# One block for four stages: halved first loads and a written order of steps for every engine

## The chip, the cores and the metric

The kernel is one launch on the 8 cores of one Trainium2 chip. The time is device microseconds of the slowest core. In a core TensorE (PE) multiplies, VectorE (DVE), ScalarE (ACT) and GpSimd (POOL) work elementwise, and SyncE (SP) issues the transfers. Every engine takes its own instructions in the order in which the program gave them; semaphores set the order between engines.

## The reference

One layer with two token mixers on the same normalised input, for a prompt of 2048 rows and 8 sequences of 8 new rows each:

```python
h = rms_norm(x, norm_g)
z = h @ w_in
q_r, k_r, v_r, g_r, c_q, c_kv, k_pe, g_m, mg_r, mg_m = jnp.split(z, _in_split_points(), axis=-1)
...
ret_o, ret_state = ret_mixer(q_r, k_r, v_r)
ret_o = head_rms(ret_o).reshape(B, S, RET_WIDTH).astype(x.dtype) * jax.nn.silu(g_r)
p_ret = ret_o @ w_br_ret
c_q = rms_norm(c_q, q_norm_g)
q = (c_q @ w_uq).reshape(B, S, MLA_HEADS, MLA_NOPE + MLA_ROPE)
...
c_kv = rms_norm(c_kv, kv_norm_g)
mla_o = mla_mixer(q_nope, q_pe, c_kv, k_pe, w_uk, w_uv) * jax.nn.silu(g_m)
p_mla = mla_o @ w_br_mla
merged = jax.nn.sigmoid(mg_r) * p_ret + jax.nn.sigmoid(mg_m) * p_mla
y = x + merged @ w_out
```

The first mixer is retention (rotary q and k, fixed decays, a running state), the second latent attention (low-rank q, a shared latent of 256 for keys and values, causal softmax; the new rows also attend to 4096 cached rows through a page table). Outputs are y, the new latents, rotated keys and states.

## The kernel before

Every core owns two of the sixteen 128-row tiles of the prompt and one of the 8 sequences. All numbers are float32; most operands are split into a rounded high part (ACT) and the rest as a low part (DVE, now and then POOL), and a product takes three matmuls, `hi*hi`, `lo*hi`, `hi*lo`, which the helper at lines 122 to 124 issues. So between PE's arrival and its data there is nearly always the pair "ACT high, DVE low".

**Stage 1** (`front`) projects x for all 16 tiles and the own sequence. It runs over a list of units, each the product of one tile with one slice of `w_in`: KU (retention keys, 512 columns), VU (values, 512), CU (latent and rotary key, 288), and units of the core's own rows. A unit has 24 matmuls. x and the weights come in with SP loads of 512 KB: `f_x` (x turned, scaled by `f_gain_t` on DVE at line 675, high part on ACT at 535, low part on DVE at 652) and `f_raw` (four pieces of a slice, high at 547, low at 680; the piece number stands in `w.0` to `w.3`). Behind unit n each engine handles the eviction of unit n-1. On PE that is `kt` (turning the rotated keys, line 920), `state` (adding a tile to the state, 909 and 910) and `ct` (turning the normalised latent `f_cn` and key `f_ke`, 932 and 933); on ACT and DVE one step `unit.n`. The last units are 62 (KU of the sequence), 63 (CU of the last tile), 64 (CU of the sequence) and 65 (VU of the sequence). After unit 63 the latent is normalised on DVE (755 to 775) and turned by `ct.64`; then DVE splits `f_pt` and `f_ct`, builds the state's output (`state_behind`, 808 to 814), normalises the sequence's latent (755 to 775 again) and makes the low parts of the sequence's values and turned keys (743, 748). SP stores latents and keys as they come. From unit 62's eviction on it also issues stage 2's loads.

Stage 1 is a block of its own. It ends with SP's waits for its stores, a clearing of its semaphores and a barrier of all engines (lines 198 and 80):

```python
sp.wait_ge(ct_st, 64 * TILES)
sp.wait_ge(out_st[1], 32)
```

**Stages 2 to 4** share one block. Stage 2 (`middle`) does the core's own retention and the sequence's attention over the cache. Its steps have short names: `ra` (retention scores), `snew` (the sequence's new state), `qsum` and `qbc` (norm of the low-rank q), `gm` (a gate slice), `gs` (that slice's weights split on ACT line 1160, DVE line 1296), `uq` (weights of the q expansion split, 1160 and 1291), `csq` (squares on ACT), `rm` (masking the scores, with a low part on POOL, 1124). Four hand-written lists, one an engine, set the order. Stage 3 (`attend`) is the prompt's attention: 12 blocks of 4 parts with steps `score` (a maximum on DVE, 1874 and 1876, then `t_nm` at 1882), `exp` (ACT 1824), `turn` (turned probabilities, high on ACT 1804, low on DVE 1850), `value`, `out`, `fold`, and for every three blocks `sum`, `norm`, `split`. Its order is one list `STEPS` that a loop makes and that all engines walk. Stage 4 (`merge`) makes the branch projections (`branch.d`: the first half of its 24 matmuls reads `n_ro`, retention's output, the second half `n_ao`, attention's), gates (`sig`, 2132), weights (`whi` 2128, `wlo` 2169) and y, also from one generated list.

```python
t.wait_ge(before["cleared"], 1)
t.wait_ge(before["mergel"], 1)
t.wait_ge(before["drained"], third.splits)
```

These waits stand in front of PE's stage 4, so `branch.0` begins after the last `split`.

Of the kernel before, what the change touches and what calls it, by code (L numbers as in the profile page):

```python
# [24 lines left out]
P = 128  # L25
# [74 lines left out]

class Parts:
# [29 lines left out]
def front(nc, T, M, E):  # L131
# [66 lines left out]
    with ExitStack() as ctx:  # L198
        A = T["at"]
        sb, ps, sem, _ = kit(nc, ctx, A["handed"])  # L200

        wa = [[sb(f"f_w{kind}{x}", [P, NKT, m], F32R, A["pages"] + x * 4 * NKT * RW if kind == KU else None) for x in range(2)]
              for kind, m in ((KU, RW), (VU, RW), (CU, CW))]
        wb = [sb(f"f_wb{x}", [P, NKT, P], F32R) for x in range(2)]
        xr, gain = sb("f_x", [P, 2, D_MODEL], F32, A["x"]), sb("f_gain", [P, D_MODEL], F32, A["gain"])
        xo = [sb(f"f_xo{x}", [P, NKT, TOK], F32R, made=E["xo"][x]) for x in range(2)]
        xt = [sb(f"f_xt{x}", [P, 2, NKT, P], F32R, A["early"] + x * 8 * NKT * P) for x in range(2)]
        ss, ms, rstd = sb("f_ss", [P, TILES + 1]), sb("f_ms", [P, TILES + 1]), sb("f_rstd", [P, TILES + 1])
        gain_t = sb("f_gain_t", [P, NKT])
# [36 lines left out]
        def order(e):  # L246
            return SCAN.index(e)
# [2267 lines left out]
```

## Time and profile before

| | |
|---|---|
| runs | 704.80, 706.69, 706.81 us; median 706.69 |
| the profiled execution | 700.06 us, span of its slowest core (5) 697.9 |
| spans of the cores | 687.4 to 697.9 us |
| mean granted TensorE clock of the cores | 0.963 to 0.978 |
| PE busy on core 5 | 640.6 us, 92% of the span |
| DVE, ACT, POOL busy | 60%, 44%, 15% |

Times in rows are microseconds from the start of core 5's span. "Idle before" is how long the engine had nothing running before that instruction; the name behind the arrow is what released it. The clock is granted as a share of full speed: 1.00 is 2.4 GHz, 0.50 is 1.2 GHz, and a number between is a mean over a stretch.

### The profile page before, as it was taken

How to read it: one execution, taken by the hardware profiler on the slowest of the kernel's cores; microseconds unless marked ns; L12 is line 12 of the kernel's file. 1: busy time of each engine (PE TensorE's matmuls, PEld its weight loads, DVE VectorE, ACT ScalarE, POOL GpSimd, SP SyncE). 2: the span in 40 equal slices, each digit the busy share in tenths (PEclk: the TensorE clock that was granted, in tenths of full speed). 3: DMA queues.
4: the chain of work that ended last, by engine and by line, in shares of the span. 5: the costliest groups of instructions: out<-in, count | busy, mean ns of one | idle time of the engine just before them, and what ended most of it. 6: DMA issues, size and time to landing. Idle time of an engine off the chain costs nothing. (4 is left out here: it accounts for less than half of the span.)

```text
span 697.9 us, 10731 instructions; the slowest of 8 cores (687.4 to 697.9 us)
## 1 busy us (share of the span) xinstructions
PE 640.6 (92%) x3923; PEld 557.8 (80%) x3923; DVE 415.8 (60%) x844; ACT 310.1 (44%) x619; POOL 103.2 (15%) x151
## 2 busy tenths in 40 slices
PE   2999999999999999998799899997899999988995
PEld 1878788989999889885599887885788798877963
DVE  4554666565544543223384769776478776875944
ACT  4523443344242332111235357853477746775622
POOL 0123222222112121121122323020000000010000
PEclk9999999999999999999688899999999999998998
DMA  8782334533445411315522355239200000695001
GB/s 247 212 278 86 115 88 144 146 100 110 121 114 161 123 40 33 93 58 142 186 77 77 111 178 196 77 111 255 63 1 0 1 2 0 201 286 193 22 0 63
DMA packets 44068, 78.66 MB, mean 113 GB/s; under 512 B 7744, under 2 KB 27600, under 8 KB 43376
## 3 DMA queue, kind: packets, MB, share of 16 engines
q1 hardware_dynamic: 43296, 73.25, 36.1%
q0 software_dynamic: 720, 4.72, 2.0%
q8 instruction: 32, 0.52, 0.3%
q14 instruction: 20, 0.16, 0.1%
HBM read 68.08 MB, written 9.87 MB: 112 GB/s over the span
## 5 line engine op out<-in xcount | busy, mean ns | idle before, releaser
L122 PE MATMUL f_bank<-f_w,f_xt 128*128 128x512 f32 (+1 forms) x336 | 122.9, 366 | 14.6 <-DVE f_w L680 14.6
L123 PE MATMUL f_bank<-f_w,f_xt 128*128 128x512 f32 (+1 forms) x336 | 120.9, 360 | 0.0
L124 PE MATMUL f_bank<-f_w,f_xt 128*128 128x512 f32 (+1 forms) x336 | 120.8, 360 | 0.0
L122 PEld LDWEIGHTS f_bank<-f_w,f_xt 128*128 128x128 f32 x336 | 63.5, 189 | 23.8 <-issue 14.7
L124 PEld LDWEIGHTS f_bank<-f_w,f_xt 128*128 128x128 f32 x336 | 63.4, 189 | 9.3
L123 PEld LDWEIGHTS f_bank<-f_w,f_xt 128*128 128x128 f32 x336 | 63.6, 189 | 8.4
L578 ACT ACTIVATE m_kw_hi<-f_kr 128x512 fp32r<-128x512 f32 (+2 forms) x20 | 11.0, 565 | 90.0 <-POOL f_kr L482 83.3
L1824 ACT ACTIVATE t_prob<-bank,t_nm 128x512 f32<-128x512 f32 x48 | 32.9, 694 | 29.4 <-DVE t_nm L1882 29.3
L732 DVE TENSOR_TENSOR m_kw_lo<-f_kr,m_kw_hi 128x512 fp32r<-128x512 f32 (+1 forms) x16 | 11.1, 691 | 53.2 <-ACT m_kw_hi L578 53.2
L1850 DVE TENSOR_TENSOR t_pt<-bank,t_pt 128x512 fp32r<-128x512 f32 x48 | 33.0, 687 | 13.7 <-ACT t_pt L1804 13.2
L122 PE MATMUL bank<-e_xo,e_gw_hi 128*128 128x264 f32 x128 | 38.5, 301 | 0.0
L123 PE MATMUL bank<-e_xo,e_gw_hi 128*128 128x264 f32 x128 | 37.5, 293 | 0.0
L124 PE MATMUL bank<-e_xo,e_gw_lo 128*128 128x264 f32 x128 | 37.3, 291 | 0.0
L122 PE MATMUL f_bank<-e_xo,f_wb 128*128 128x264 f32 x120 | 34.2, 285 | 0.0
L123 PE MATMUL f_bank<-e_xo,f_wb 128*128 128x264 f32 x120 | 34.1, 284 | 0.0
L124 PE MATMUL f_bank<-e_xo,f_wb 128*128 128x264 f32 x120 | 34.0, 283 | 0.0
L612 ACT ACTIVATE f_pt<-f_bank 32x128 fp32r<-32x128 f32 x16 | 4.3, 267 | 66.3 <-PE f_bank L933 62.8
L1973 PE MATMUL bank<-t_pt,t_v 128*128 128x256 f32 x192 | 31.7, 288 | 1.0 <-ACT t_o L1804 1.0
L1959 PE MATMUL bank<-m_ident,t_prob 128*128 128x128 f32 x192 | 28.9, 273 | 3.1 <-ACT t_prob L1824 2.9
L1973 PEld LDWEIGHTS bank<-t_pt,t_v 128*128 128x128 f32 x192 | 28.0, 189 | 4.0 <-issue 1.2
L1804 ACT ACTIVATE t_pt<-bank 128x512 fp32r<-128x512 f32 x48 | 28.9, 601 | 3.6 <-PE bank L1959 3.0
L477 POOL TENSOR_TENSOR f_kr<-f_kr,m_ks 128x512 f32<-128x512 f32 (+1 forms) x17 | 21.9, 1287 | 55.2 <-DVE m_ks L724 55.2
(423 smaller groups left out, 1755.0 us busy)
## 6 DMA issues: line engine op xcount, KB each, us to landing
f_raw<-in_w_in SPq DMA_DIRECT2D x23, 512.0 KB, 7.1
e_gw_raw<-in_w_in SPq DMA_DIRECT2D x16, 512.0 KB, 4.1
f_x<-in_x_turned SPq DMA_DIRECT2D x14, 512.0 KB, 5.4
f_rows<-in_x_all SPq DMA_DIRECT2D x14, 512.0 KB, 6.4
between_CT<-f_ct SPq DMA_DIRECT2D x32, 128.0 KB, 4.4
e_ct<-between_CT SPq DMA_DIRECT2D x8, 512.0 KB, 10.8
e_w<-in_w_branch SPq DMA_DIRECT2D x8, 512.0 KB, 7.6
e_wo<-in_w_out SPq DMA_DIRECT2D x1, 4096.0 KB, 20.9
```

The source lines that it names most:

```text
L122: pe.matmul(out, lh, rh, start=start, stop=False)
L123: pe.matmul(out, lh, rl, start=False, stop=False)
L124: return pe.matmul(out, ll, rh, start=False, stop=stop)
L477: g.tensor_tensor(kr[0:r], kr[0:r], ks[0:r], ALU.add).then_inc(S["kadd"], 1)
L578: i = a.activation(kw[0][0:r, c], kr[0:r, c], ACT.Copy, scale=far)
L612: a.activation(pt[0][:], bk[0:ROPE, 7, KL:KL + P], ACT.Copy).then_inc(S["cth"], 1)
L732: v.tensor_tensor(kw[1][0:r], kr[0:r], kw[0][0:r].bitcast(F32), ALU.subtract).then_inc(S["klo"], 1)
L1804: a_.activation(out, src, ACT.Copy).then_inc(S[name], 1)
L1824: a_.activation(prob[:, u % 2, b], bk[:, b], ACT.Exp, bias=nm[:, u % 2, e:e + 1], accum_out=total[:, u // PER, u % PER, b:b + 1]).then_inc ...
L1850: v.tensor_tensor(out, src, hi.bitcast(F32), ALU.subtract).then_inc(S[name], 1)
L1959: i = t.transpose(bk[:, bank(s), j * P:(j + 1) * P], prob[:, u % 2, b, j * P:(j + 1) * P], ident[:])
L1973: i = t.matmul(bk[:, VALUES, n * 2 * P:(n + 1) * 2 * P], vv[:, k, (2 * a + e) % HALF], pt[b][:, j].rearrange("p x q -> p (x q)"), start=k ...
```

## The change

Stage 1 is put into the block of the other three. Its semaphores are waited for by stage 2 directly, and POOL clears them in a step of stage 2 (`2:clear.0`), on which some thirty later steps wait. Stages 1 and 2 share the accumulation memory (`f_bank` becomes `bank`). In short:

```diff
-    with ExitStack() as ctx:
-        sb, ps, sem, _ = kit(nc, ctx, A["handed"])
+    sb, ps, sem, taken = kit(nc, None, A["handed"])
...
-        block = ctx.enter_context(nc.Block())
+    block = stage = Parts()
...
-            sp.wait_ge(ct_st, 64 * TILES)
-            sp.wait_ge(out_st[1], 32)
```

New waits in stage 2: POOL's first step (`ready`, the constants that `qsum` multiplies by) waits for the sequence's turned keys (`ktl`), for all projections and for the latents' stores (`ct_st`); ACT's `csq` waits for `ktl` and for two stored latents; PE's `ra.0` for the state's output and two turned tiles, `snew` for `ktl`:

```diff
+                g.wait_ge(first.S["ktl"], OT + 1)
+                g.wait_ge(first.S["proj"], first.units)
+                g.wait_ge(first.ct_st, 64 * TILES)
...
+                a.wait_ge(first.S["ktl"], OT + 1)
+                a.wait_ge(T["stored"]["latents1"], 32)
...
+                if i == 0:
+                    t.wait_ge(first.S["kvt"], 5)
+                    t.wait_ge(first.S["ktl"], OT)
...
+                t.wait_ge(first.S["ktl"], OT + 1)
```

The first load of x is cut in two of 256 KB, the gain goes ahead of it, and the second tile's x moves behind the four pieces of weights. Unit 0 starts on the first half:

```diff
-            load_x(0)
-            load_w(0)
-            load_w(1)
-            load_x(1)
-            for i in range(2, RING):
+        load_first(0)
+        load_w(0)
+        load_first(1)
+        for i in range(1, RING):
...
+        load_x(1)
```

Every engine now walks a list of its own through all four stages (`TENSOR`, `SCALAR`, `VECTOR`, `GPSIMD`; `plan` cuts it into runs of one stage). PE's passage from stage 1 to 2 reads:

```diff
+1:project.62 1:state.64 1:project.63 1:kt.62 1:project.64 1:project.65 1:ct.64 1:kt.65 2:ra.0 2:snew.0 2:ra.1 2:qsum.0 2:qbc.0 2:gm.0 2:ra.2 2:da.0 2:ra.3
```

Before, it was `62 kt.62 63 64 state.64 ct.64 65 kt.65`, the barrier, then `ra.0 ra.1 qsum snew qbc gm.0`.

DVE at that place, before: the split latent (779), the state's output (808 to 814), the sequence's latent (755 to 775), its values and keys (743, 748), then the barrier's branch.

```order
L779 TENSOR_TENSOR f_ct_147<-f_bank,f_ct_146 128x256
L808 TENSOR_TENSOR m_ks<-m_s_56 128x512
L811 TENSOR_TENSOR m_ks<-m_ks,f_bank 128x512 x2
L814 TENSOR_SCALAR m_ks<-m_ks 128x128 x4
L755 TENSOR_SCALAR f_cst<-f_csum 8x1
L763 SCALAR_TENSOR_TENSOR f_ka<-f_bank,f_cp 8x32
L765 SCALAR_TENSOR_TENSOR f_kb<-f_bank,f_cp 8x16 x2
L771 TENSOR_TENSOR m_ke<-f_ka,f_kb 8x32
L775 SCALAR_TENSOR_TENSOR m_cn<-f_bank,f_crs,f_kvg 8x256
L743 SCALAR_TENSOR_TENSOR m_vo<-f_bank,m_vo 8x4x128
L748 TENSOR_TENSOR m_kt_lo<-f_bank,m_kt_hi 128x4x8
L198 UNCONDITIONAL_BRANCH
```

After (lines 20 or more higher: 800, then 829 to 835, 776 to 796, 764), the split of `uq` (1329) stands ahead of the state's output, and that of the first gate slice (1334) ahead of the sequence's values and keys.

```order
L800 TENSOR_TENSOR f_ct_147<-bank,f_ct_146 128x256
L1329 TENSOR_TENSOR d_uq_lo<-e_uq_raw,d_uq_hi 128x768
L829 TENSOR_TENSOR m_ks<-m_s_56 128x512
L832 TENSOR_TENSOR m_ks<-m_ks,bank 128x512 x2
L835 TENSOR_SCALAR m_ks<-m_ks 128x128 x4
L776 TENSOR_SCALAR f_cst<-f_csum 8x1
L784 SCALAR_TENSOR_TENSOR f_ka<-bank,f_cp 8x32
L786 SCALAR_TENSOR_TENSOR f_kb<-bank,f_cp 8x16 x2
L792 TENSOR_TENSOR m_ke<-f_ka,f_kb 8x32
L796 SCALAR_TENSOR_TENSOR m_cn<-bank,f_crs,f_kvg 8x256
L1334 TENSOR_TENSOR e_gw_lo<-e_gw_raw_105,e_gw_hi 128x1024
L764 SCALAR_TENSOR_TENSOR m_vo<-bank,m_vo 8x4x128
```

Two splits of stage 2 moved from behind the barrier to ahead of the keys `ktl`.

DVE in stage 3, from the second turned part of one block to the maximum `t_nm` of the next, before (1850 is a turned part, 1876 and 1874 the parts of the maximum):

```order
L1850 TENSOR_TENSOR t_pt_4140<-bank,t_pt_4140 128x4x128
L1876 TENSOR_REDUCE t_mx<-bank 128x1
L1850 TENSOR_TENSOR t_pt_4141<-bank,t_pt_4141 128x4x128
L1874 ISA bank,t_mx<-bank,t_hide 128x512
L1874 ISA t_mx 128x1
L1874 ISA bank,t_mx<-bank,t_hide 128x512
L1874 ISA t_mx 128x1
L1882 TENSOR_REDUCE t_nm<-t_mx 128x1
L1850 TENSOR_TENSOR t_pt_4142<-bank,t_pt_4142 128x4x128
```

After (1908, 1936, 1934, 1942 are the same lines):

```order
L1936 TENSOR_REDUCE t_mx<-bank 128x1
L1908 TENSOR_TENSOR t_pt_215<-bank,t_pt_215 128x4x128
L1934 ISA bank,t_mx<-bank,t_hide 128x512
L1934 ISA t_mx 128x1
L1934 ISA bank,t_mx<-bank,t_hide 128x512
L1934 ISA t_mx 128x1
L1942 TENSOR_REDUCE t_nm<-t_mx 128x1
L1908 TENSOR_TENSOR t_pt_216<-bank,t_pt_216 128x4x128
```

One turned part moved from ahead of the maximum to behind it. PE, ACT and other blocks have changes of this kind in stages 2 and 3.

ACT from stage 3 to stage 4, before (1804 `n_ao_hi` is the last `split`, 2128 `whi`, 2132 `sig`):

```order
L1804 ACTIVATE t_o<-bank 128x256
L1843 ACT_TABLE_LOAD
L1843 ACTIVATE t_nm<-t_nm 128x1
L1804 ACTIVATE n_ao_hi<-t_aof 128x256
L2128 ACTIVATE y_w_hi<-e_w_94 128x1024
L2132 ACTIVATE e_z<-e_z 128x1056
L2128 ACTIVATE y_w_hi<-e_w_95 128x1024
```

After (1862, 2192, 2196):

```order
L1862 ACTIVATE t_o<-bank 128x256
L2192 ACTIVATE y_w_hi<-e_w_94 128x1024
L2196 ACT_TABLE_LOAD
L2196 ACTIVATE e_z<-e_z 128x1056
L1901 ACTIVATE t_nm<-t_nm 128x1
L1862 ACTIVATE n_ao_hi<-t_aof 128x256
L2192 ACTIVATE y_w_hi<-e_w_95 128x1024
```

The last `split` moved behind `whi.1` and `sig.0`; DVE's list has `wlo.1` ahead of its part too, and `sum.3` ahead of `fold.10`. On PE the three waits stand in front of `branch.0`, the third only in front of its second half:

```diff
-        t.wait_ge(before["drained"], third.splits)
...
+                    if d == 0 and b:
+                        t.wait_ge(before["drained"], third.splits)
```

## Rows read from the trace of the kernel before

**Rows 1.** The page: busy time of each engine, and one of its costliest groups.

```profile
PE 640.6 (92%) x3923; PEld 557.8 (80%) x3923; DVE 415.8 (60%) x844; ACT 310.1 (44%) x619; POOL 103.2 (15%) x151
...
L1850 DVE TENSOR_TENSOR t_pt<-bank,t_pt 128x512 fp32r<-128x512 f32 x48 | 33.0, 687 | 13.7 <-ACT t_pt L1804 13.2
```

**Rows 2.** What PE waits for, whole span: total, times, longest.

```profile
PE bank L122 <- DMA e_ct<-between_CT: 4.3, 4, 2.6
...
PE bank L122 <- POOL d_a_lo L1124: 0.8, 1, 0.8
```

**Rows 3.** Timeline of the start: start, duration, instruction, idle before and releaser.

```profile
13.45 0.77 PE L122 MATMUL f_bank<-f_w,f_xt 128*128 128x512 f32 x1 [13.45 <-DVE f_w L680]
...
13.46 1.06 ACT L547 ACTIVATE f_w<-f_raw 128x1024 fp32r<-128x1024 f32 x1 [0.72 <-DMA f_raw<-in_w_in]
...
14.36 1.22 DVE L675 TENSOR_TENSOR f_x<-f_x,f_gain_t 128x1024 f32<-128x1024 f32 x1
...
19.25 0.19 PEld L122 LDWEIGHTS f_bank<-f_w,f_xt 128*128 128x128 f32 x1 [0.43 <-DVE f_w L680]
...
33.84 0.47 PE L122 MATMUL f_bank<-f_w,f_xt 128*128 128x512 f32 x1 [1.10 <-DVE f_w L680]
```

**Rows 4.** Timeline from the end of stage 1 to stage 2.

```profile
330.51 0.66 PE L932 MATMUL f_bank<-m_ident,f_cn 128*128 128x128 f32 x2 [2.97 <-DVE f_cn L775]
...
334.81 0.49 DVE L814 TENSOR_SCALAR m_ks<-m_ks 128x128 f32<-128x128 f32 x3
...
336.26 0.47 DVE L775 SCALAR_TENSOR_TENSOR m_cn<-f_bank,f_crs,f_kvg 8x256 f32<-8x256 f32 x1 [0.44 <-POOL f_crs L490]
...
338.12 0.41 PE L920 MATMUL f_bank<-m_ident,f_kr 8*128 8x8 f32 x4
...
338.85 0.68 DVE L743 SCALAR_TENSOR_TENSOR m_vo<-f_bank,m_vo 8x512 fp32r<-8x512 f32 x1 [2.12 <-ACT m_vo L596]
...
342.60 0.55 PE L122 MATMUL bank<-m_qr_hi,m_kt_hi 128*128 128x256 f32 x1 [4.06 <-PEq L80]
...
343.67 1.22 DVE L1296 TENSOR_TENSOR e_gw_lo<-e_gw_raw,e_gw_hi 128x1024 fp32r<-128x1024 f32 x1 [4.04 <-ACT e_gw_hi L1160]
...
345.30 2.78 PE L1473 MATMUL bank<-d_ones,d_osq 128*128 128x2 f32 x18
...
350.01 0.80 PE L1497 MATMUL bank<-d_qdg,d_ones 128*128 128x256 f32 x1
...
351.59 0.94 DVE L1291 TENSOR_TENSOR d_uq_lo<-e_uq_raw,d_uq_hi 128x768 fp32r<-128x768 f32 x1
```

**Rows 5.** Busy time by engine, granted clock, DMA share, GB/s, by stretch.

```profile
317.82:319.68 1.86, 1.86 (x10) 0.77 (x9) 0.69 (x1) 0.60 (x1) 0.00 (x0) 1.00 0.00 0
...
330.00:340.00 10.00, 8.03 (x31) 3.19 (x31) 5.40 (x18) 1.55 (x6) 0.72 (x2) 0.83 0.86 282
...
340.00:350.00 10.00, 7.40 (x38) 7.17 (x38) 2.06 (x6) 3.49 (x4) 1.98 (x8) 0.54 0.31 85
```

**Rows 6.** Waits of PE in stage 3: total, times, longest.

```profile
PE bank L1959 <- ACT t_prob L1824: 2.9, 3, 1.1
...
PE bank L122 <- DVE t_pt L1850: 2.1, 4, 0.9
...
PE bank L1973 <- ACT t_o L1804: 1.0, 1, 1.0
```

**Rows 7.** Timeline from stage 3 to stage 4.

```profile
625.61 0.59 DVE L1891 TENSOR_TENSOR t_aof<-bank,t_gm 64x128 f32<-64x128 f32 x2
...
626.76 2.00 DVE L1907 TENSOR_TENSOR t_dg<-m_ident,t_rinv 128x512 f32<-128x512 f32 x1
...
628.91 1.10 PE L1988 MATMUL bank<-t_dg,t_ones 128*128 128x512 f32 x2 [1.14 <-DVE t_dg L1907]
...
631.96 0.56 PE L122 MATMUL bank<-n_ro_hi,e_w_hi 128*128 128x264 f32 x1 [1.95 <-DVE n_ao_lo L1916]
...
632.21 1.07 ACT L2132 ACTIVATE e_z<-e_z 128x1056 f32<-128x1056 f32 x1
```

More of the change, by code:

```diff
@@ new lines, in front @@
+    raw = [sb(f"f_raw{i}", [P, NKT * P], F32, p) for i, p in enumerate((A["raw"], A["raw"] + 4 * NKT * P, A["kt_hi"], A["kt_lo"]))]
+    rows_of = sb("f_rows", [P, D_MODEL], F32, A["s0"] + 8 * RH * RD)
+    grown, before = sb("f_grown", [P, RH, RD], F32, A["vo"] + 8 * RH * RD), sb("f_before", [P, 2, LOW])
+    names = ("sq mean rs scaled turned xhi xlo whi wlo proj cqs t1 t2 kadd kmul khi klo vhi vlo csq cst crs cn ka ke "
+             "state wlow scale crr ctt cth ctl ktt kth ktl swp rsin radd qhi qlo sig zg s0h s0l send half kvt idx").split()
@@ L1046, in middle @@
     names = ("ready si_h si_l csq qsum qst qrs qdg qbc cqn cqh cql uqh uql ra am ah al da ad adh adl snew snew_v ro oe doe osq dod "
-             "rsum hm1 hm hrp hr dg rbc os1 roh rol head qn q1 qadd qh ql_ qd ql qlh qll qph qp2 "
-             "turn lth ltl score low sa new lnh lnl nlow nsa nhid nm exp rinv prob prh prl nph npl "
-             "nath natl natp nnh nnl value upk oc fold ol up ao aoh aol ghi glo gate ge").split()
-    S = {x: sem("d_" + x) for x in names}
+             "rsum hm1 hm hrp hr dg os1 head qn q1 qadd qh ql_ qd ghi glo gate ge").split()
+    later = ("turn lth ltl score low sa new lnh lnl nlow nsa nhid nm exp rinv prob prh prl nph npl nath natl nnh nnl value upk oc ol "
+             "up ao aoh aol ql qlh qll qph qp2 rbc roh rol").split()
+    S = {x: sem("d_" + x) for x in [*names, "passed"]}
     came = E["sem"]
@@ L1054, in middle @@
     zg_st = [sem(f"d_zg_st{u}") for u in range(2)]
+    n_early = len(taken)
+    for x in first.taken:
+        nc.release_semaphore(x)
+    S |= {x: sem("d_" + x) for x in later}
     st_out = T["stored"]["state_s"]
@@ L2328, in program, with plan @@
     M, N, E = persistent(nc, T["at"]), handed_on(nc, T["at"]), ahead(nc, T["at"])
-    front(nc, T, M, E)
-    rear(nc, T, M, N, E)
+    stages_of(nc, T, M, N, E)
     nc.clear_and_free_semaphores([*T["stored"].values(), *E["sem"].values()])
     nc.all_engine_barrier()
-def rear(nc, T, M, N, E):
+def plan(order):
+    runs = []
+    for word in order.split():
+        stage, step = word.split(":")
+        name, *numbers = step.split(".")
+        if not runs or runs[-1][0] != int(stage):
+            runs.append((int(stage), []))
+        runs[-1][1].append((name, *map(int, numbers)))
+    return runs
@@ new lines @@
+2:gm.1 2:head.0 2:ro.0 2:ro.1 2:head.1 2:gm.2 2:head.2 2:ro.2 2:ro.3 2:gm.3 2:do.0 2:head.3 2:head.4 2:gm.4 2:rsum.0 2:head.5 2:head.6 2:gm.5 2:head.7 2:rbc.0
+2:gm.6 2:turn.0 2:ql.0 2:turn.1 2:gm.7 2:score.0 2:new.0 2:gm.8 2:turn.2 2:score.1 2:turn.3 2:score.2 2:gm.9 2:turn.4 2:score.3 2:turn.5 2:score.4 2:gm.10
+2:turn.6 2:score.5 2:turn.7 2:score.6 2:score.7 2:gm.11 2:prob.0 2:gm.12 2:value.0 2:prob.1 2:prob.2 2:value.1 2:gm.13 2:value.2 2:value.3 2:prob.3 2:own.0
+2:gm.14 2:value.4 2:gm.15 2:value.5 2:last.0 2:value.6 2:value.7 2:up.0 3:keys.0.0 3:values.0.0 3:keys.0.1 3:values.0.1 3:keys.0.2 3:values.0.2 3:keys.0.3
@@ L2343, in rear @@
         fourth = merge(nc, T, M, N, E, third)
+        stages = {1: first, 2: second, 3: third, 4: fourth}
         block = ctx.enter_context(nc.Block())
```

1616 lines of the change are left out of this document (869 added, 747 removed).

## The prediction

> **What bounds the kernel now.** I read the page first: PE is busy for 640.6 of 697.9 us, and no other engine is near it [rows 1]. So the time is PE's work, at the clock it is granted, plus the places where PE stands still: some 57 us, of which 13.45 are the start [rows 3] and about 8 the end. The view of PE's waits says which places these are, and the timeline of each says what the wait ended on. The largest that the change touches: two at the passage from stage 1 to 2 (2.97 for the normalised latent, 4.06 for the barrier) [rows 4], about 6 us in pieces of at most 1.1 in stage 3 [rows 6], and 1.14 and 1.95 before stage 4 [rows 7]. 4.3 us are waits for latents that the other cores stored, on transfers whose loads the change issues in the same order [rows 2]; that region I leave out of the sum. The third view is the clock. Between 330 and 350 it was 0.83 and then 0.54 on average [rows 5], so PE's work there is dearer than elsewhere: half of what runs at 1.2 GHz would be saved at 2.4.
>
> **The change, part by part.** *Start.* PE waits until 13.45 for the first low part of weights [rows 3]. With halves and the gain in front it can begin several microseconds earlier, but not finish earlier. The fourth quarter of unit 0 waited for `w.3` until 19.25 [rows 3]. Loads land in the order asked for. The third piece of weights landed at 13.46 (the ACT row there waited for it), the fourth one 512 KB load later, about 15.3 (an estimate: 512 KB at the 282 GB/s of the fullest stretch in [rows 5] are 1.9). Now the second tile's x is last, so it lands at about 15.3, and DVE's list has `gain.1 x.1` ahead of `w.3`: 15.3 + 1.22 (gain) + 1.06 (ACT high) + 1.22 (low) + 1.22 (`w.3` low) = 20.0, with 1.22 and 1.06 from the rows at 14.36 and 13.46. So unit 0 ends 0.8 later than before. That is covered: PE stood 1.10 us before 33.84 for the weights of the next slice [rows 3], whose chain begins with the squares of the row load behind the last CU weights and is not moved. What is left of the 1.10 still waits. I take 0. Bounds: -1.0 (if that chain slips with DVE's late `w.3`) and +1.1 (if the whole wait goes).
>
> Against the halves the Trainium skill (DMA: Bandwidth & Descriptors, section Bandwidth) speaks: it wants transfers of 1 MiB or more and lists 138 GB/s for 64 KB against 341 GB/s for 1 MB. An estimate from that page's two durations (0.95 and 6.15 us, 256 KB in between at about 2.0) makes two halves some 0.5 us longer than one load of 512 KB. By it the start would be 0.5 worse, still inside the 1.10, and the sum the same. No row shows a 256 KB load among its like.
>
> *Passage from stage 1 to 2.* Removed: the barrier's wait of 4.06, the wait of 2.97 before `ct.64`, because units 64 and 65 now run ahead of it, and with that the idleness that took the clock down in unit 65. That unit ran from 331.0 to 338.1, 7.1 us [rows 4]; at full clock it is 24 steps of 0.233 (8 of the same shape issued in 1.86 us; the row's ten count the two still running at its start [rows 5]), 5.6. So PE would finish unit 65 at 338.1 - 2.97 - 0.5 (`ct.64` itself) - 1.5 = 333.1 instead of 338.1. But what comes next hangs on DVE, and DVE's list has got longer. From `ct.64` on PE to the end of the state's output the trace has 330.51 to 335.30, 4.8 us, and to the end of the sequence's latent (336.73) another 1.4 [rows 4]. In between now stand the split of `uq`, 0.94, and that of the first gate slice, 1.22; then come the values and the keys, 0.7. From a `ct.64` at 333.1: 4.8 + 0.9 + 1.4 + 1.2 + 0.7 = 9.0, so `ktl` is there at 342.1. `snew`, second in PE's queue, waits for it, and with it `ra.1`, `qsum` and all behind. Then 8 steps of `snew` and 6 of `ra.1`, all of 256 columns and still at 1.2 GHz (0.213 each, 3.0 together; the 12 of `ra` took 2.7 from 342.60 to 345.30), `qsum` 2.8, and 1.9 from its end to `qbc` (348.08 to 350.01): 349.8 against 350.01 [rows 4]. Gain 0.2. The barrier's 4.06 and the 2.97 turn into waits before `kt.65`, `ra.0` and `snew`. Two further waits are nearly as late: POOL's `ready` and ACT's `csq` want stored latents, and `qsum` wants both. The stores hang on `ct.64`, and had landed when the barrier let go at 342.60, since SP waits for them ahead of it; with `ct.64` 2.6 later they are there by 345.2 at the latest, where `qsum` needs them at 345.1. Bounds: +3.7 (half of the 7.4 us between 342.60 and 350.01 if the clock stays at 1.0 there) and -2 (stores that land 3 us later than I think).
>
> *Stage 2.* The one PE wait that the lists attack is that for the low part of masked scores, 0.8 [rows 2]: ACT's `rm.1` stands three places earlier. I take +0.8. Heads are taken up earlier on ACT too, but `rbc` still waits for the last head. Bounds -1.2 and +2: one gate split (1.22) more, or fewer, ahead of a step that PE waits for.
>
> *Stage 3.* Three PE waits are for the first exponentials of a block, 2.9 together [rows 6]; the exponentials read `t_nm`, the last maximum of the block. The new DVE order takes one turned part (1850, 0.69 on average [rows 1]) from ahead of that maximum. So each of the three loses about 0.7, some 2.0, and the wait of 1.0 for `t_o` about half, 0.5. I take +2.5. Bounds: +4.5 (three quarters of the 6.0 in the rows) and -2 (the same 0.69 now late for `value` in three places).
>
> *Stage 3 to 4.* `sum.3` ahead of `fold.10` starts the diagonal (2.00) 0.59 earlier, the length of the fold rows in front of it [rows 7], so `norm.3` on PE too. Then `branch.0`'s first half needs only retention's output and starts right behind `norm.3`: the 1.95 goes. Its 12 matmuls of 264 columns take 2.6 us even at 1.2 GHz (0.22 each). In that time the second half must become ready. The normalisation on DVE and the split on ACT and DVE took the 1.95 between `norm.3` and `branch.0`; `wlo.1`, a split of the size that took 1.22 [rows 4], now stands between them on DVE, and about 0.4 of it passes while ACT makes its part: 2.7 to 2.8. ACT is free by then: `whi.1` and `sig.0` (1.07 [rows 7], the first of the same shape) follow the last `out` and fill the time in which it idled. So the second half is late by 0.1 to 0.2 at most, which I neglect. +1.95 + 0.59, and 0.45 for a clock that falls less: 3.0. Bounds +4.5 (no low clock) and +1 (the ACT work comes late by 1.5).
>
> Sum: 0 + 0.2 + 0.8 + 2.5 + 3.0 = 6.5. The profiled execution took 700.06, so 693.6 on its scale. The runs' median, 706.69, is 1.0095 times that execution: **700.1 us**.
>
> **Rivals.** *The barrier's whole price comes back* (14 in 100). If DVE and ACT are not late, the passage gives 4.06 + 2.97 + 1.5 = 8.5 in place of 0.2; sum 14.8, time 691.8. For it: DVE was busy for only 5.4 and 2.1 of the two 10 us around the passage [rows 5]. Against it: the chain above is one of latency, in which each link is a row.
>
> *Half clock over the passage* (8 in 100). PE now stops four times for 1 to 3 us there, where it stopped twice. The rows show that the clock was down after both longer stops [rows 5]. If it falls already in unit 65, that unit takes 24 x 0.43 = 10.3 instead of 5.6, `ct.64` and all behind it are 4.7 late; sum 1.8, time 704.9. The Trainium skill says the same of a matmul loop that waits for data between bursts: every burst begins cold (TensorE: Matmul & The Clock Gate, section HAM oscillation). The trace agrees for waits of 2.97 and 4.06; ahead of unit 65 there is now none.
>
> *The new orders are worth nothing* (16 in 100). Stages 2 and 3 give 0, the passage 0, only the halved wait of `branch.0` its 1.95: 698.1, or 704.7. PE's pieces of wait in stage 3 are short and change places easily.
>
> *Slower: turned parts come late in stage 3* (9 in 100). A score ahead of a turned part puts that part 0.69 later, and `value` waits for it: PE already stood four times, 2.1 in all, for line 1850 [rows 6]. With one such wait in each of the 12 blocks, 8.3 us, and the 2.5 not gained, the sum is -4.3: 711.0. It decides from about 6 blocks on (4.1 us), where the other terms are eaten up. Against it: 48 such parts cost PE only those 2.1 so far, and its own list was moved along, with scores and keys between a turn and the `value` that reads it.
>
> *The change does little of what it says* is the forecast's own term for the passage, where the barrier becomes waits of the same length.
>
> **How the numbers follow.** My forecast, with 698 to 703 as its own range, has 46 in 100; 7 more are for two or three good bounds at once, about 695. The range has to hold the rival of the returned barrier and those near 705: 690 to 707 leaves out the slower case and half of what lies above. Differences under 0.3% (2.1 us) can't be told from none here. Faster: 14 + 7 + 45 of the forecast + 5 of the worthless orders + 4 of the clock, 0.75. Same: 1 + 8 + 3 = 0.12. The rest, 3 + 1 + 9, is 0.13.
>
> **What would show it.** PE's first matmul before 10 us, and one at about 20 with a wait behind the fourth piece; 33.8 unmoved. Unit 65 ending near 333, then PE waiting for line 951 or `ra.0`, and for `ktl` before `snew` until about 342; `qbc` within 1 us of 350. The waits for `t_prob` under 1 us in all. `branch.0` starting within 0.2 of `norm.3`'s end, some 2.5 earlier counted from `fold.11`. I am wrong if `snew` starts before 339 (then the barrier was worth its price), if the clock in 340 to 350 is near 1.0, or if stage 3 shows more waits than 6 us.

## The result and the profile after

The changed kernel takes 698.26 us (median of 4 runs, 697.38 to 698.90), the kernel before in the same comparison 706.07: a ratio of 0.9888, 95% interval 0.9863 to 0.9912. It is faster by 0.9 to 1.4%, and the time lies 1.8 us under the 700.1 that was predicted.

In the first profiled execution of the change the cores of one die were granted 0.81 of the clock in parts of stage 1, and all cores in a part of stage 4, so the change is read from a second one, taken in the same comparison as some experiments, where it ran at a ratio of 0.9869 [0.9829, 0.9909].

The page of that second profile (core 1, the slowest): its first line, the busy times and the turned parts, which answer to [rows 1].

```profile
span 693.3 us, 10717 instructions; the slowest of 8 cores (678.4 to 693.3 us)
...
PE 642.0 (93%) x3923; PEld 560.4 (81%) x3923; DVE 416.9 (60%) x846; ACT 310.2 (45%) x620; POOL 103.2 (15%) x151
...
L1908 DVE TENSOR_TENSOR t_pt<-bank,t_pt 128x512 fp32r<-128x512 f32 x48 | 32.6, 688 | 8.5 <-ACT t_pt L1862 7.6
```

PE is as busy as before (642.0 against 640.6) in a span 4.6 shorter: what went away is idleness. The slowest core is not the same in the two kernels, and the cores of one execution end up to 15 us apart (678.4 to 693.3 here). So the stretches below are means over all eight cores of one profiled execution each, between the first PE instructions of a kind. In us:

```
                          start  passage  stage 2  keys   stage 3  norm.3 to  rest   end
                          (a)    (b)      (c)      (d)    (e)      branch.0   
before                    75.2   41.8     123.4    18.9   134.7    2.6        63.7   693.4
before, a second profile  76.0   41.2     123.4    18.4   134.9    2.5        63.4   693.0
the change                77.0   43.5     122.6    18.4   128.1    0.0        63.9   686.6
after minus before        +1.4   +2.0     -0.8     -0.25  -6.7     -2.55      +0.35
the prediction             0     -0.2     -0.8      0     -2.5     -3.0 (with the step before it)
(a) from the start to the third latent that PE turns; from there to (b) 233.1 in all three
(b) from the last tile but one, turned by ct, to the first gate product (gm.0)
(c) to the first product on a stored latent  (d) to the first on stage 3's keys  (e) to the second matmul of norm.3
```

The differences add up to 6.55 us, the prediction's sum was 6.5. That agreement is not one of the terms: the start and the passage lost 3.4 us that were forecast as nothing or a small gain, and stage 3 gave 4.2 more than it was thought to. That the sum came out so close is luck.

**The start** in the second profile, one row each of DVE and PE where it matters (start, duration, instruction, idle before and releaser); it answers to [rows 3].

```profile
11.08 0.77 PE L133 MATMUL bank<-f_w,f_xt 128*128 128x512 f32 x1 [11.08 <-DVE f_w L701]
...
16.46 1.23 DVE L696 TENSOR_TENSOR f_x<-f_x,f_gain_t 128x1024 f32<-128x1024 f32 x1 [0.31 <-DMA f_x<-in_x_turned]
...
20.09 3.83 DVE L701 TENSOR_TENSOR f_w<-f_raw,f_w 128x1024 fp32r<-128x1024 f32 x4
...
21.36 0.50 PE L133 MATMUL bank<-f_w,f_xt 128*128 128x512 f32 x1 [3.43 <-DVE f_w L701]
...
22.31 0.63 PE L133 MATMUL bank<-f_w,f_xt 128*128 128x512 f32 x1
22.74 0.63 PE L134 MATMUL bank<-f_w,f_xt 128*128 128x512 f32 x1
...
36.31 0.40 PE L133 MATMUL bank<-f_w,f_xt 128*128 128x512 f32 x1
```

PE starts 2.4 us earlier and stops before the fourth piece of weights, 3.43 us long, where only its weight load stood for 0.43 before. The second tile's x came in at 16.46, not at 15.3, and the fourth low part let PE go on at 21.36, not at 20.0. The matmul steps behind that stop are 0.43 apart and not 0.23. The first product on the next slice of weights, at 33.84 behind a wait of 1.10 before, comes at 36.31 and waits for nothing: PE itself is late for it.

**The passage** in the second profile; it answers to [rows 4].

```profile
336.80 0.96 DVE L1329 TENSOR_TENSOR d_uq_lo<-e_uq_raw,d_uq_hi 128x768 fp32r<-128x768 f32 x1
...
336.83 0.38 PE L951 MATMUL bank<-m_ident,f_kr 8*128 8x8 f32 x4 [1.36 <-DVE f_ct L800]
...
339.86 0.58 PE L133 MATMUL bank<-m_qr_hi,m_kt_hi 128*128 128x256 f32 x1 [2.65 <-DVE m_ks L832]
...
342.01 1.23 DVE L1334 TENSOR_TENSOR e_gw_lo<-e_gw_raw,e_gw_hi 128x1024 fp32r<-128x1024 f32 x1
...
343.76 0.17 DVE L769 TENSOR_TENSOR m_kt_lo<-bank,m_kt_hi 128x32 fp32r<-128x32 f32 x1
...
343.98 0.57 PE L1541 MATMUL bank<-m_vo,m_kw_hi 8*128 8x256 f32 x1 [2.47 <-DVE m_kt_lo L769]
...
347.43 2.78 PE L1517 MATMUL bank<-d_ones,d_osq 128*128 128x2 f32 x18
...
352.28 1.22 PE L1545 MATMUL bank<-d_qdg,d_ones 128*128 128x256 f32 x2 [2.07 <-DVE d_qdgd L1349]
```

The two waits of before, 2.97 and 4.06, have become four: 1.36 before `kt.65`, 2.65 before `ra.0`, 2.47 before `snew` for the low part of the keys (`ktl`), 2.07 before `qbc`. Both splits of stage 2 stand in DVE's row ahead of `ktl`.

The stretches of [rows 5] in the second profile (length, busy time and count of PE, PEld, DVE, ACT, POOL, granted clock, DMA share, GB/s):

```profile
330.00:340.00 10.00, 5.99 (x31) 2.58 (x28) 5.38 (x15) 2.61 (x8) 2.17 (x4) 0.97 0.97 305
340.00:350.00 10.00, 7.53 (x36) 6.99 (x37) 3.35 (x13) 3.21 (x5) 1.83 (x9) 0.50 0.49 123
```

Unit 65 now runs at full clock, and all that follows the waits runs at 1.2 GHz.

**Stages 3 and 4** in the second profile: PE's waits there, which answer to [rows 6].

```profile
PE bank L2048 <- DVE t_dg L1967: 1.2, 1, 1.2
PE bank L2019 <- ACT t_prob L1882: 0.8, 1, 0.8
PE bank L133 <- DVE t_pt L1908: 0.5, 1, 0.5
PE bank L2019 <- DVE t_aof L1973: 0.5, 1, 0.5
PE bank L133 <- ACT t_prob L1882: 0.4, 1, 0.4
```

The exponentials cost 1.2 in two places where they cost 2.9 in three, the turned parts 0.5 where they cost 2.1, and the wait for `t_o` is gone. The end of stage 3, which answers to [rows 7]:

```profile
624.61 2.36 POOL L1857 TENSOR_TENSOR e_w_lo<-e_w,e_w_hi 128x1024 fp32r<-128x1024 f32 x1 [151.65 <-ACT e_w_hi L1862]
624.75 2.77 DVE L1967 TENSOR_TENSOR t_dg<-m_ident,t_rinv 128x512 f32<-128x512 f32 x1
...
627.66 1.10 PE L2048 MATMUL bank<-t_dg,t_ones 128*128 128x512 f32 x2 [1.23 <-DVE t_dg L1967]
...
628.20 0.68 PE L133 MATMUL bank<-n_ro_hi,e_w_hi 128*128 128x264 f32 x1
...
629.69 1.23 DVE L2234 TENSOR_TENSOR y_w_lo<-e_w,y_w_hi 128x1024 fp32r<-128x1024 f32 x1
629.69 0.42 ACT L1862 ACTIVATE n_ao_hi<-t_aof 128x256 fp32r<-128x256 f32 x1 [0.74 <-DVE t_aof L1973]
...
630.83 0.42 DVE L1976 TENSOR_TENSOR n_ao_lo<-t_aof,n_ao_hi 128x256 fp32r<-128x256 f32 x1
...
631.30 0.39 PE L133 MATMUL bank<-n_ao_hi,e_w_hi 128*128 128x264 f32 x1 [1.07 <-DVE n_ao_lo L1976]
```

`branch.0` starts with no wait behind `norm.3`; its second half then waits 1.07 for the last split, whose low part stands behind `wlo.1` (629.69, 1.23 long) on DVE. PE waits for the diagonal as long as before (1.23 against 1.14).

### The profile page after: what moved, and what is told of

It is laid out like the page before. It is cut to its first block and busy times, and to the rows that moved or that the text cites. A ratio compares the mean times of both kernels' runs of the same rounds, so it can differ in the third digit from the quotient of the medians.

```text
span 696.4 us, 10717 instructions; the slowest of 8 cores (685.7 to 696.4 us)
## 1 busy us (share of the span) xinstructions
PE 645.2 (93%) x3923; PEld 564.5 (81%) x3923; DVE 416.6 (60%) x846; ACT 309.7 (44%) x620; POOL 103.2 (15%) x151
## 5 line engine op out<-in xcount | busy, mean ns | idle before, releaser
L133 PE MATMUL bank<-f_w,f_xt 128*128 128x512 f32 (+1 forms) x336 | 126.0, 375 | 13.9 <-DVE f_w L701 13.9
L134 PE MATMUL bank<-f_w,f_xt 128*128 128x512 f32 (+1 forms) x336 | 124.1, 369 | 0.0
L135 PE MATMUL bank<-f_w,f_xt 128*128 128x512 f32 (+1 forms) x336 | 124.0, 369 | 0.0
L133 PEld LDWEIGHTS bank<-f_w,f_xt 128*128 128x128 f32 x336 | 66.1, 197 | 24.1 <-issue 10.4
L135 PEld LDWEIGHTS bank<-f_w,f_xt 128*128 128x128 f32 x336 | 66.3, 197 | 9.6
L134 PEld LDWEIGHTS bank<-f_w,f_xt 128*128 128x128 f32 x336 | 66.2, 197 | 8.6
L630 ACT ACTIVATE f_pt<-bank 32x128 fp32r<-32x128 f32 x16 | 4.3, 267 | 69.7 <-PE bank L964 65.0
L133 PE MATMUL bank<-e_xo,f_wb 128*128 128x264 f32 x120 | 34.7, 289 | 0.0
L134 PE MATMUL bank<-e_xo,f_wb 128*128 128x264 f32 x120 | 34.7, 289 | 0.0
L135 PE MATMUL bank<-e_xo,f_wb 128*128 128x264 f32 x120 | 34.5, 288 | 0.0
L799 DVE TENSOR_TENSOR f_pt<-bank,f_pt 32x128 fp32r<-32x128 f32 x16 | 4.5, 279 | 41.4 <-ACT f_ct L631 41.4
L2033 PEld LDWEIGHTS bank<-t_pt,t_v 128*128 128x128 f32 x192 | 26.4, 189 | 2.8 <-issue 0.9
```

The source lines that it names most:

```text
L133: pe.matmul(out, lh, rh, start=start, stop=False)
L134: pe.matmul(out, lh, rl, start=False, stop=False)
L135: return pe.matmul(out, ll, rh, start=False, stop=stop)
L630: a.activation(pt[0][:], bk[0:ROPE, 7, KL:KL + P], ACT.Copy).then_inc(S["cth"], 1)
L799: v.tensor_tensor(pt[1][:], bk[0:ROPE, 7, KL:KL + P], pt[0][:].bitcast(F32), ALU.subtract).then_inc(S["ctl"], 1)
L2033: i = t.matmul(bk[:, VALUES, n * 2 * P:(n + 1) * 2 * P], vv[:, k, (2 * a + e) % HALF], pt[b][:, j].rearrange("p x q -> p (x q)"), start=k ...
```

## The experiments

The theory was the prediction's own: the passage turns a barrier into a chain of DVE work of the same length, stage 3 gains because a turned part leaves the way to the maximum, and stage 4 gains because half of `branch.0` need not wait. Against it stood, once the result was seen, that a stretch gains or loses by something else (the place of the splits, the order of PE's own list, the halved loads). Kernels measured together share their runs of the kernel before; the table has the ratio to that, and the stretches of the table above.

```
                 ratio, 95% interval        start  passage  stage 3  norm.3 to branch.0  end
the change       0.9869 [0.9829, 0.9909]    77.0   43.5     128.1    0.0                 686.6
w3_first         0.9864 [0.9828, 0.9901]    78.3   43.5     128.3    0.0                 690.3
x1_early         0.9861 [0.9831, 0.9891]    77.0   43.5     128.2    0.0                 687.7
one_load         0.9891 [0.9862, 0.9919]    75.3   43.5     128.1    0.0                 687.0
stage3_old       0.9974 [0.9949, 0.9999]    76.9   43.5     134.8    0.0                 693.5
branch_whole     0.9905 [0.9867, 0.9943]    78.3   43.5     128.3    3.2                 692.0
splits_late      0.9873 [0.9834, 0.9912]    77.3   41.2     127.8    0.0                 685.2
ct_early         0.9862 [0.9831, 0.9893]    77.5   43.1     128.2    0.0                 689.5
passage_old      0.9854 [0.9830, 0.9879]    76.2   39.3     128.1    0.0                 684.1
both             0.9826 [0.9797, 0.9855]    77.1   39.1     128.4    0.0                 682.5
```

An interval is some 5 us wide, so a stretch of 2 us is told from the profile and not from the ratio.

**The two kernels once more.** Nothing is edited; these give each kernel a profile beside those of the experiments.

> The kernel before, unchanged, once more with a profile. In the changed kernel's profile the four cores of one die were granted 0.8125 of the clock for some 52 us of stage 1 and all cores for some 15 us of stage 4; the profile of before has only 1.0 and 0.5. If that third level comes with the change, this look shows none of it again and a time near 700. If it comes and goes with the execution, this look has it too, and a time nearer to 706.

> The changed kernel, unchanged, on the chip of the other experiments, for comparison. Both theories on the clock: if the third level (0.8125) of its first profile belongs to the change, it is here again; if not, only 1.0 and 0.5 show and the means of the eight cores are those of w3_first: ct of the first tile at 41.6, kt.65 to the first gm 16.8, first t_k to norm.3 127.8. Ratio to before 0.989.

The second profile of before took 699.88 us, with a passage of 41.2 and stage 3 of 134.9: its stretches repeat within 0.8. Those of the change are the third line of the first table. Neither profile shows the 0.81 of the change's first one, so it does not come with the change.

**The start.** Two orders in which the fourth piece of weights does not wait behind the second tile's x:

```diff
 # w3_first: ACT's and DVE's lists
-1:w.2 1:gain.1 1:x.1 1:w.3 1:unit.0
+1:w.2 1:w.3 1:gain.1 1:x.1 1:unit.0
```

> Changed kernel with one edit: the split of the fourth piece of weights (w.3) stands ahead of the second tile's x on ACT and DVE. Theory: the halves cost time because w.3 waits behind x that lands last; PE's wait before the last quarter of unit 0 (2.2 to 4.5 us at about 20) shrinks to some 1.5 before unit 1, its clock doesn't fall there, and the time falls by 2 to 4 us. Rival: the next slice's chain (rows of x, squares) sets the start of KU 0 anyway; the time falls by less than 1.

```diff
 # x1_early: the loads on SP, and gain.1 ahead of w.2 on DVE
-        for i in range(1, RING):
-            load_w(i)
+        load_w(1)
         load_x(1)
+        for i in range(2, RING):
+            load_w(i)
```

> Changed kernel with the second tile's x loaded behind w1 again (as before) and its gain ahead of w.2 on DVE; the halves stay. Since w3_first moved nothing: theory now that unit 1, not unit 0, is what the late x1 delays, with the eviction of its values in front of the next weights on ACT and DVE. Then the first latent is turned at 39 to 40 (mean of cores) instead of 41.7, and the time falls by 1.5 to 3. Rival: the start is set by the load of the second rows; no change.

And the loads of before, whole and in their old order, on which the engines still work in halves (the waits for them changed to match):

```diff
 # one_load
-        sp.dma_start(gain_t[:], T["norm_gain_turned"]).then_inc(gain_in, 16)
-        load_first(0)
+        load_x(0)
         load_w(0)
-        load_first(1)
-        for i in range(1, RING):
-            load_w(i)
+        sp.dma_start(gain_t[:], T["norm_gain_turned"]).then_inc(gain_in, 16)
+        load_w(1)
         load_x(1)
+        for i in range(2, RING):
+            load_w(i)
```

> Changed kernel with the loads of the start as before: the first x in one load of 512 KB, the gain behind the first weights, the second x behind w1; ACT and DVE still work on the first x in halves. Theory: what the start lost (first latent turned at 41.4 in place of 39.8, mean of cores) came with the halved loads and the order of the gain; it comes back, 1.5 us, time lower by 1 to 2. Rival: the lost time is not in the loads (x1_early already had the second x back, at 41.0); first latent still at 41 and the time the same.

PE's rows in x1_early, and then in one_load:

```profile
17.20 0.47 PE L133 MATMUL bank<-f_w,f_xt 128*128 128x512 f32 x1 [0.43 <-DVE f_w L702]
...
19.60 0.49 PE L133 MATMUL bank<-f_w,f_xt 128*128 128x512 f32 x1 [0.77 <-DVE f_w L702]
```

```profile
12.29 0.76 PE L133 MATMUL bank<-f_w,f_xt 128*128 128x512 f32 x1 [12.29 <-DVE f_w L701]
...
20.43 0.50 PE L133 MATMUL bank<-f_w,f_xt 128*128 128x512 f32 x1 [0.78 <-DVE f_w L701]
```

x1_early cuts the stop from 3.43 to 0.77 and lets PE go on 1.8 us earlier, and the start as a whole is the same 77.0; w3_first doesn't shorten it either. In means over the eight cores x1_early brings the first product on the next slice from 35.3 (the seven profiles with the change's start) to 34.1; at the first latent 0.6 is left of that, and at the third 0.2 (77.0 against 77.2). So the stop is not what made the start longer up to the third latent. one_load gives 75.3, like before; but both, below, has the very same start and 77.1. The seven profiles with the change's start have 76.2 to 78.3, mean 77.2; the four with whole loads (two of before, these two) 75.2 to 77.1, mean 75.9. A loss of about 1.3 us goes with the halved loads, but single profiles overlap, and of the three profiled together the two with whole loads (75.3 and 77.1) are on average no better than passage_old with halves (76.2). Two earlier points are clearer. The first four pieces of weights and two tiles of x have all landed at 15.2 to 15.5 with whole loads (mean 15.3) and at 15.5 to 16.1 in the nine profiles with halves (mean 15.8). The first latent is turned at 39.1 to 40.8 with whole loads and at 41.0 to 42.1 with halves, with no overlap. So some of the loss is there early on; what becomes of it by the third latent, and how much is the halving and how much the order, stays open.

**Stage 3.** PE, ACT and DVE walk the old generated order through stage 3, with the new passage into stage 4:

```diff
 # stage3_old: DVE's list, one place of many like it
-3:turn.0.0 3:score.1.0 3:values.0.6 3:score.1.1 3:values.0.7 3:score.1.2 3:turn.0.1 3:turn.0.2 3:score.1.3
+3:turn.0.0 3:score.1.0 3:values.0.6 3:values.0.7 3:turn.0.1 3:score.1.1 3:turn.0.2 3:score.1.2 3:score.1.3
```

> Changed kernel with stage 3's old order of steps on all engines (the passage to stage 4 kept as in the change: sum.3 ahead of fold.10, the last split behind whi.1 and sig.0). Theory from the two profiles: stage 3 (first t_k product to norm.3) takes 134.4 us in the old order and 127.6 in the new, so this is 6 to 7 us slower than the changed kernel, with PE waits of about 5.7 instead of 1.7. Rival, my forecast's size: 2.5 slower.

PE's waits in stage 3 of stage3_old:

```profile
PE bank L2019 <- ACT t_prob L1882: 2.9, 3, 1.1
...
PE bank L133 <- DVE t_pt L1908: 2.1, 4, 0.8
PE bank L133 <- DVE t_k L1908: 0.7, 3, 0.2
```

The waits of [rows 6] are back to a tenth, stage 3 takes 134.8 as before, and the ratio goes to 0.9974. The order of stage 3 is therefore worth 6.7 us, the largest part of all.

**Stage 3 to 4.** All of `branch.0` waits for the last split again, with the new orders kept:

```diff
 # branch_whole
-                    if d == 0 and b:
+                    if d == 0 and not b:
                         t.wait_ge(before["drained"], third.splits)
```

> Changed kernel in which branch.0 waits for the last split in front of its first half again. Theory: the 2.5 us between norm.3 and branch.0 come back, less the 1.1 that the second half waits now; the time rises by 1.5 to 3 (a low clock behind the longer wait included). Rival: the branch weights' loads, not its start, set the end of stage 4; no change.

The timeline of PE in branch_whole:

```profile
629.47 1.10 PE L2048 MATMUL bank<-t_dg,t_ones 128*128 128x512 f32 x2 [1.23 <-DVE t_dg L1967]
...
633.20 0.36 PE L133 MATMUL bank<-n_ro_hi,e_w_hi 128*128 128x264 f32 x1 [2.63 <-DVE n_ao_lo L1976]
```

The wait is 2.63, longer than the 1.95 of before: `wlo.1` now stands ahead of the split's low part on DVE. `whi.1` and `sig.0` don't delay its high part: ACT is idle for 0.74 just before it. Without the halved wait the new order alone would have lost time here (3.2 from `norm.3` to `branch.0`, against 2.6). The halved wait takes 3.2 off the front and leaves 1.07 before the second half. From `branch.0` to the end both kernels take 63.9, because the first half, which runs on without a stop, takes 2.03 at full clock where it takes 2.76 at a mean clock of 0.56 in branch_whole.

**The passage.** The two splits of stage 2 go back behind the sequence's keys:

```diff
 # splits_late: DVE's list; on ACT the same, with csq.0 ahead of them
-1:unit.64 2:uq.0 1:unit.65 2:gs.0 1:unit.66 2:qsum.0
+1:unit.64 1:unit.65 1:unit.66 2:uq.0 2:gs.0 2:qsum.0
```

> Changed kernel with the first splits of uq and of the gate weights behind the last unit's eviction on ACT and DVE instead of ahead of it. Theory: the chain of DVE work between ct.64 and ktl sets PE's passage; it is 0.94 + 1.20 = 2.1 shorter, so snew and qbc come 2 us earlier, the wait of 2.3 to 3.0 before snew nearly goes, and the time falls by about 2. Rival 1: the stores of the latents then set it (POOL's constants and csq wait for them), and nothing is gained before qsum. Rival 2: the gain is given back at the wait for the other cores' latents at 475 to 500; time the same.

The last tile's latent is turned before unit 65, as before, with its normalisation ahead of the other:

```diff
 # ct_early: PE's list; unit.63 and unit.64 exchanged on the three others
-1:project.64 1:project.65 1:ct.64 1:kt.65
+1:project.64 1:ct.64 1:project.65 1:kt.65
```

> Changed kernel with ct.64 ahead of project.65 on PE again, and the evictions of units 62 and 63 exchanged on ACT, DVE and POOL so that the latent is ready for it. Theory: in the change the DVE chain behind ct.64 starts only after unit 65 (5.6 us); begun earlier, ktl comes some 2.6 earlier (then the landing of the first gate weights, for which ACT waits ahead of it, sets it), qbc too, and the time falls by 2 to 3. Rival: PE now waits for the latent in front of unit 65, as it did before the change (2.97), and nothing is won.

PE's whole passage in the order of before, and the splits late, but without the barrier:

```diff
 # passage_old: PE's list, beside the edit of splits_late
-1:project.62 1:state.64 1:project.63 1:kt.62 1:project.64 1:project.65 1:ct.64 1:kt.65 2:ra.0 2:snew.0 2:ra.1 2:qsum.0 2:qbc.0
+1:project.62 1:kt.62 1:project.63 1:project.64 1:state.64 1:ct.64 1:project.65 1:kt.65 2:ra.0 2:ra.1 2:qsum.0 2:snew.0 2:qbc.0
```

> Changed kernel with the order of before at the passage on PE (kt.62 behind project.62, ct.64 ahead of project.65, ra.0 ra.1 qsum snew), and the splits behind the last eviction as in splits_late; still no barrier. Theory: the new order, not the missing barrier, made the passage longer (ct of tile 14 to the first gm 43.5 us, before 41.6): this one takes 39 to 40.5, and the time is 3 to 4 lower than the changed kernel's. Rival 1: stores of the latents (POOL's constants, csq) then hold qsum until after 343; gain at most 2, as in splits_late. Rival 2: given back at the wait for the other cores' latents.

PE's timeline in the three, splits_late, ct_early and passage_old, with one row of ACT in the second and the third:

```profile
344.70 0.57 PE L1541 MATMUL bank<-m_vo,m_kw_hi 8*128 8x256 f32 x1 [1.82 <-DVE m_kt_lo L769]
...
353.01 1.22 PE L1545 MATMUL bank<-d_qdg,d_ones 128*128 128x256 f32 x2 [2.08 <-DVE d_qdgd L1349]
```

```profile
334.64 0.39 PE L133 MATMUL bank<-f_w,e_xo 128*8 128x512 f32 x1 [2.52 <-DVE m_ks L745]
...
343.23 1.06 ACT L1192 ACTIVATE e_gw_hi<-e_gw_raw 128x1024 fp32r<-128x1024 f32 x1 [4.42 <-DMA e_gw_raw<-in_w_in]
...
346.28 0.57 PE L1541 MATMUL bank<-m_vo,m_kw_hi 8*128 8x256 f32 x1 [3.77 <-DVE m_kt_lo L769]
```

```profile
332.37 0.44 PE L963 MATMUL bank<-m_ident,f_cn 128*128 128x128 f32 x2 [2.97 <-DVE f_cn L796]
...
343.01 0.86 ACT L1201 ACTIVATE d_osq<-m_cq 128x792 f32<-128x792 f32 x1 [2.28 <-DMA out_pe_p<-f_ke]
...
343.93 1.73 PE L1517 MATMUL bank<-d_ones,d_osq 128*128 128x2 f32 x18 [1.95 <-ACT d_osq L1201]
...
348.59 1.22 PE L1545 MATMUL bank<-d_qdg,d_ones 128*128 128x256 f32 x2 [1.79 <-DVE d_qdgd L1349]
```

The late splits shorten the wait before `snew` to 1.82 and the passage by 2.3. ct_early is no help: the wait only moves, to 2.52 in front of unit 65 and 3.77 before `snew`, because the gate's split still stands ahead of the keys, and its weights land only at 343.2: ACT stands 4.42 for them. passage_old is the shortest, 39.3, with the wait of 2.97 for the latent back in it and 1.95 for ACT's squares where the barrier was. The squares in turn wait 2.28 for a stored key, so part of what the barrier waited for is still waited for. With the old order on PE the barrier's removal is thus worth 41.5 - 39.3 = 2.2 us, and the new order of the passage costs 43.5 - 39.3 = 4.2: 2.3 for the early splits, 1.9 for PE's order.

**A better kernel.** The edits of one_load and passage_old together:

> one_load and passage_old together. If both theories hold: mean of the cores' spans 4 to 5 lower than the changed kernel's 686.6, ratio to before 0.980 to 0.983. If only the passage: 0.982 to 0.985.

both took 689.09 us, a ratio of 0.9826 [0.9797, 0.9855], the lowest measured, and its eight cores end at 682.5 on average, 4.1 before those of the change. It is faster than before beyond doubt. That it also beats the change rests on the stretch of the passage (39.1 against 43.5) and on these means, for the two intervals overlap between 0.983 and 0.986. That one_load adds anything to passage_old in it is not shown: passage_old alone has 0.9854 [0.9830, 0.9879] and 39.3, and the start of both is 77.1 against 76.2 there.

## Why the prediction was right or wrong

The direction held, and the time lies in the range and 1.8 us from the forecast. Of the five terms only that of stage 2 had its size, though, and the start and stage 3 fell outside the bounds given for them; that the sum came out is because the errors cancel.

**Start: forecast 0, measured +1.4 in the table.** That PE would start early and stop again before the fourth piece was right, with 11.08 for "before 10" and 21.36 for 20.0. The step that failed is the cover: the wait of 1.10 before the next slice was to take up the delay, and 33.8 was to stay unmoved. It became 36.31 on core 1, with no wait left, and in the mean of the eight cores 35.4 for 33.3. Up to the third latent, in means of the cores, PE begins 2.8 earlier (10.4 for 13.3). But a step, from one matmul's start to the next one's, is longer than the usual one of its shape by 8.5 in all where it holds a wait (5.0 before), and by 4.7 where it doesn't (3.9 before): the granted clock there is 0.96 and was 0.98. The first stop alone is not the 1.4, as x1_early, which has lost it, is no shorter by the third latent; the rest of the cause is open.

The sum also had no price for the loads themselves. It had the second x land where the fourth piece had, at 15.3; the six loads were complete 0.5 later (15.8 for 15.3). Its sentence on the two halves, by the Trainium skill (DMA: Bandwidth & Descriptors, section Bandwidth), made the start 0.5 worse (an estimate). The landings agree with that size, but halves also mean one load more to issue and another order, so the halving was not isolated. And "loads land in the order asked for" held for the pieces in the sum, not for all: before, on core 5, the load of `f_wk` landed at 15.3, ahead of that of `f_rows` at 16.5, which was asked for earlier.

**Passage: forecast a gain of 0.2, measured a loss of 2.0.** The step that failed is the 350.01 that the sum was set against. The chain itself was right: from `ct.64` to `ktl` 9.0 was forecast, and core 2 of the change shows 8.8 (334.34 to 343.10). But [rows 4] are those of the slowest core, where the barrier cost 4.06. On most cores it cost less (2.3 on five of eight, and on six in the second profile); this is core 2 of the kernel before:

```profile
336.62 0.55 PE L122 MATMUL bank<-m_qr_hi,m_kt_hi 128*128 128x256 f32 x1 [2.29 <-PEq L80]
```

Core by core the passage, stretch (b) above, takes

```
core                      0     1     2     3     4     5     6     7
before                    42.0  43.2  40.3  41.4  42.5  43.4  40.9  40.9
before, a second profile  40.9  42.8  40.9  40.9  40.9  43.9  40.5  39.0
the change                43.4  43.6  43.4  43.4  43.4  43.4  43.4  43.4
splits_late               41.2  41.2  41.2  41.2  41.2  41.2  41.2  41.2
```

On core 5 the forecast of no change was exact: 43.4 and 43.4. Cores 1 and 5 are the late ones before, and the other six are quicker than the chain that takes the barrier's place, which is the same on every core because it is made of the core's own work. The rival in which the barrier's whole price returns is out: the keys bound the change there, as splits_late shows, where they come earlier and every core gains the same.

**Half clock.** The rival had unit 65 at 1.2 GHz; it ran at full clock (0.97 between 330 and 340). Behind the waits the clock fell further than before, to 0.50 between 340 and 350 (0.54 in [rows 5], 0.71 in the second profile of before). The rule beside that rival, that bursts between waits begin cold (the Trainium skill, TensorE: Matmul & The Clock Gate, section HAM oscillation), agrees with these rows: three waits of 2.0 to 2.7 and no recovery between them.

**Stage 2: forecast 0.8, measured 0.8.** The wait for the low part of the masked scores is gone. No run isolates it, and this stretch lies between 122.5 and 123.1 in the profiles that have the change's passage, against 123.4 before, so 0.3 to 0.9 is what can be said.

**Stage 3: forecast 2.5, measured 6.7.** The mechanism was right, as stage3_old shows by putting the waits back. The size was wrong twice. First, the term counted too few waits. On core 2 of the two kernels, 13 waits of 8.4 in all became 5 of 2.9, or 5.5 less. The exponentials went from 3.0 to 0.4 (2.6, forecast at 2.0), `t_o` from 1.6 to 0 (forecast at 0.5), and the turned parts from 2.1 to 0.5, which the term had dropped as if no order could reach them. Keys gave 0.4, and a new wait of 0.5 appeared. Second, a wait costs more than its row says. A matmul row is 0.39 long and the next begins 0.23 after its start, so a stop also loses the 0.16 by which the two overlap. The traces bear this out. On all eight cores stage 3 has the same 815 matmuls in both kernels; if each step, from one start to the next, is compared with the median of its shape, the steps that hold a wait take 10.5 too long before and 4.0 in the change, while the waits shown in them are 8.4 and 3.1. The excess is 0.16 a wait in both, and the steps without a wait differ by 0.3 at most. So the waits and their lost overlap are the whole gain of this stage.

**Stage 3 to 4: forecast 3.0, measured 2.2** (2.55 at `branch.0`, 0.35 given back behind it). The 1.95 went as forecast. The second half was to be late by 0.1 to 0.2 "which I neglect"; it waited 1.08 in the mean of the cores. The chain to the last split was not the mistake: 2.5 from the end of `norm.3`, forecast at 2.7 to 2.8. The first half was: it was priced at 2.6, at half clock, and took 2.03 at a granted clock of 1.00, from 0.56 before `norm.3` had ended. What the clock gave there went into the wait. And the 0.59 for an earlier diagonal did not come. The diagonal did begin 0.7 earlier, counted from the end of PE's last fold, but its row on DVE was 2.77 long and not 2.00, on every core, and PE waited 1.23 for it.

**Rivals that fell.** New orders worth nothing: stage 3 alone gives 6.7. Turned parts late in stage 3: their waits went down, not up. The barrier's whole price of 8.5: the change gave none of it back, and passage_old 2.2.

The measured ratio asks for 7.9 us of 706, with 6.2 to 9.7 in its interval; the table's 6.55 lies in it.

## What to carry to other kernels

Price a barrier on every core, not on the slowest alone: its wait was 2.3 on one core and 4.1 on another of the same execution, and the chain that replaced it cost the same on all. Work of the next stage that is pulled ahead of a barrier should stand behind the last links of the old stage's chain: two splits of 2.2 us ahead of the keys cost 2.3. Where many short waits of PE hang on one order of an elementwise engine, count all waits that this order can reach, and for each add the overlap that is lost beside the idle time shown.

## What was not expected of the hardware

DVE's row for the diagonal, the same instruction and shape, takes 2.00 on every core before and 2.77 with the change. POOL's split of a slice of weights runs beside it in both, for 1.45 of it before and for 2.2 in the change. The row grew by as much as the overlap did; that the one causes the other was not tested.

The start differs by nearly 2 us between one_load (75.3) and both (77.1), which have the same instructions there in the same order, while their stage 3 agrees within 0.3; a cause was not found. A stop in the start costs little by the third latent even where the clock falls behind it: the steps after PE's 3.43 are 0.43 apart for a while, and the start is no longer than in x1_early, whose stop is 0.77.
